# Four experts of 32 places side by side on TensorE, in a two-block kernel with a mixture of 32 experts

**Profiler page.** The page is one execution under the profiler, slowest core; times in us unless marked ns, Lnnn a source line. Parts: engine busy times, 40 slices in busy tenths (PEclk is TensorE's granted clock), DMA queues, the critical chain, the costliest instruction groups (busy, mean ns, idle before and its releaser), DMA issues.

```text
span 945.9 us, 14145 instructions
## 1 busy us (share of the span) xinstructions
PE 916.0 (97%) x5866; PEld 646.5 (68%) x5866; DVE 502.1 (53%) x871; ACT 331.3 (35%) x531; POOL 36.3 (4%) x39
## 2 busy tenths in 40 slices
PE   7999999999999899999999989999999899999997
PEld 6997734443344434444453389989999899999886
DVE  6785612221232312123221189999979977766642
ACT  5832210100111001010101088656686655544541
POOL 1000000000000000000000000124210000000000
PEclk9999999999999989999999999999999999999999
DMA  9997799999999999999999994644225635654301
GB/s 327 402 396 311 301 389 429 427 430 428 430 430 431 429 429 430 431 430 429 430 429 424 420 392 147 248 153 168 96 85 188 258 112 198 228 199 179 134 0 45
DMA packets 28982, 289.45 MB, mean 306 GB/s; under 512 B 3057, under 2 KB 6385, under 8 KB 12401
## 3 DMA queue, kind: packets, MB, share of 16 engines
q1 hardware_dynamic: 28192, 286.91, 74.3%
q10 hardware_dynamic: 720, 1.57, 0.5%
HBM read 287.43 MB, written 1.05 MB: 305 GB/s over the span
## 4 chain that ended last, share of the span: by engine, by line
PE 75%; DVE 11%; SPq 6%; DMA 3%; ACT 2%; issue 2%; DVEq 0%; ACTq 0%
PE ps L279 74%; DVE wl L275 5%; SPq L2326 5%; DMA ring<-in_w_pg 2%; DMA ring<-in_w_in 1%; ACT wh L268 1%; PE ps L1081 1%; DVE arena L1578 1%; DVE arena L393 1%; SPq L2335 1%; DVE arena L611 0%; DVE arena L1971 0%; DVE arena L2042 0%; ACT h_h L1449 0%; DVE arena L1486 0%
## 5 line engine op out<-in xcount | busy, mean ns | idle before, releaser
L279 PE MATMUL ps<-ring,arena 128*64 128x512 f32 x1216 | 340.5, 599 | 3.8 <-issue 3.7
L275 DVE TENSOR_TENSOR wl<-ring,wh 128x1024 fp32r<-128x1024 f32 x150 | 180.2, 1235 | 33.9 <-ACT wh L268 33.8
L279 PEld LDWEIGHTS ps<-ring,arena 128*64 128x64 f32 x1216 | 109.2, 138 | 122.5 <-issue 120.8
L268 ACT ACTIVATE wh<-ring 128x1024 fp32r<-128x1024 f32 x150 | 151.7, 1049 | 45.2 <-PE ps L279 30.7
L279 PE MATMUL ps<-arena 128*64 128x512 f32 (+4 forms) x448 | 157.7, 521 | 2.2 <-DVE arena L1767 1.1
L1186 DVE SCALAR_TENSOR_TENSOR arena<-ps,arena 128x512 f32<-128x512 f32 x16 | 12.0, 751 | 203.2 <-PE ps L279 203.2
L279 PEld LDWEIGHTS ps<-arena 128*64 128x64 f32 (+2 forms) x448 | 54.9, 144 | 88.9 <-issue 82.6
L279 PE MATMUL ps<-up_h,wh 128*128 128x256 f32 x352 | 85.5, 281 | 1.1 <-ACT up_h L2031 1.1
L279 PE MATMUL ps<-up_l,wh 128*128 128x256 f32 x352 | 82.1, 280 | 0.0
L1256 ACT ACTIVATE y_h<-ps 128x512 fp32r<-128x512 f32 x32 | 19.0, 596 | 151.9 <-PE ps L279 151.9
L279 PEld LDWEIGHTS ps<-up_h,wh 128*128 128x128 f32 x352 | 66.3, 188 | 1.3 <-issue 1.3
(11 more groups left out here) (283 smaller groups left out, 1484.8 us busy)
## 6 DMA issues: line engine op xcount, KB each, us to landing
ring<-in_moe SPq DMA_DIRECT2D x69, 2048.0 KB, 23.1
arena<-in_moe SPq DMA_DIRECT2D x17, 2048.0 KB, 23.1
ring<-in_w_in SPq DMA_DIRECT2D x12, 2048.0 KB, 9.4
ring<-in_w_up SPq DMA_DIRECT2D x11, 2048.0 KB, 7.9
ring<-in_moe SPq DMA_DIRECT2D x24, 512.0 KB, 15.2
ring<-in_w_dn SPq DMA_DIRECT2D x5, 2048.0 KB, 7.8
ring<-in_w_out SPq DMA_DIRECT2D x4, 2048.0 KB, 16.0
arena<-in_moe SPq DMA_DIRECT2D x8, 512.0 KB, 14.3
```

The source lines that it names most:

```text
L268: e.activation(wh(i), raw_piece(i), ACT.Copy).then_inc(*hi.up(i))
L275: e.tensor_tensor(wl(i), raw_piece(i), wh(i), SUB).then_inc(*lo.up(i))
L279: return e.matmul(o, l, r, start=first, stop=final, skip_group_check=True)
```

**Old kernel.**

| what | value |
|---|---|
| median of three runs | 947.64 us |
| profiled execution, its time | 947.66 us |
| profiled execution, its span | 945.9 us |
| TensorE busy, granted clock | 97%, 0.996 |
| VectorE, ScalarE, GpSimd busy | 53%, 35%, 4% |
| HBM read, mean rate over the span | 287.43 MB, 305 GB/s |
| mixture of experts, from the first gather to the last scatter | 108.7 to 550.1 us |

**Computes.**

```python
g_logits = (t @ w_group) + b_group
g_w, g_idx = lax.top_k(jax.nn.softmax(g_logits), 1)          # 1 group of 4
e_logits = einsum('td,gde->tge', t, w_router) + b_router
e_val, e_idx = lax.top_k(e_sel, 2)                           # 2 experts of its 8
for g in range(4):
    a = einsum('td,edf->tef', t, w_gate[g])                  # 1024 -> 512
    b = einsum('td,edf->tef', t, w_up[g])
    hid = silu(a) * b * comb[:, g, :, None]
    y = y + einsum('tef,efd->td', hid, w_down[g])            # 512 -> 1024
```

**Change tried.**

1. `CAP` is 32, a step takes `NX` = 4 experts, and there are 8 steps. The four results lie in partitions 0, 32, 64 and 96 of one bank, in four column tiles. A gather still makes 256 columns, now 8 experts x 32 places, once for two steps.
2. A slot no longer holds one matrix of one expert but a quarter of the matrices of four: for g and u two blocks of 128 features ("chunks") of all four experts, for d one block of 128 of all four. The bytes of a slot and of the whole are the same; the host lays the weights out in this way.
3. A slot is free after its quarter of a half step (`gu` and `dn` have a signal for each quarter). The loading in pieces in step with step 0 is gone, and so are the quarters for the last experts. Only the very last chunk comes in two halves.
4. In step 0 the first three parts of half g stand between the parts of gather(0), the fourth behind turn_places, then weigh(0).
5. In the last step alone, spare products follow each chunk: `busy(q, n)` issues n matmuls of 128 x 512 in bank 4, whose results nobody reads (ten after most chunks, three after the third d chunk, five between the halves of the last).
6. The branch `over` reads its weights in four pieces, since they now lie in four slots.

```diff
-CAP = 64
-NP = NE // 2
-NQ = NE // 4
+CAP = 32
+NX = 4
+NP = NE // NX
+NQ = NP // 2
...
-    return [(k, 2 * q + r) for q in range(NP) for k in "gud" for r in range(2)]
+    return [(k, NX * q + t) for q in range(NP) for k in "gud" for t in range(4)]
...
-        gu = sig("gu", [(q, k) for q in range(NP) for k in "gu"])
-        dn = sig("dn", [(q, n) for q in range(NP) for n in range(2)])
+        gu = sig("gu", [(q, k, t) for q in range(NP) for k in "gu" for t in range(4)])
+        dn = sig("dn", [(q, x) for q in range(NP) for x in ("f0", "f1", "f2", 0, 1)])
...
             if name in ("g", "u"):
-                return [gu.at(n // 2, name)]
+                return [gu.at(n // 4, name, n % 4)]
             if name == "d":
-                return [dn.at(n // 2, 1)]
+                return [dn.at(n // 4, ("f0", "f1", "f2", 1)[n % 4])]
...
-                for r in range(2):
-                    x = 2 * q + r
-                    k = mm(e, ps[3][64 * r:64 * r + 64, 0:256], ident[0:NE, x:x + 1].to_broadcast([NE, CAP]), POT[0:NE, :], True,
+                for r in range(NX):
+                    x = NX * q + r
+                    k = mm(e, ps[3][CAP * r:CAP * r + CAP, 0:256], ident[0:NE, x:x + 1].to_broadcast([NE, CAP]), POT[0:NE, :], True,
                            True)
...
+            def busy(q, n):
+
+                if q == NP - 1:
+                    for x in range(n):
+                        mm(e, ps[4][:, :], X1H[:, 0, 0:128], X1H[:, 0, 0:512], True, True)
+
+            def part(q, key, t):
+
+                bk = "gu".index(key)
+                wv = slot(key, NX * q + t).rearrange("p (c r n) -> p c r n", c=2, r=NX)
+                e.wait_ge(*loaded(key, NX * q + t))
+                if bk == 0:
+                    e.wait_ge(*hc_.at(q // 2, t))
+                    if t == 0:
+                        e.wait_ge(*(silu.at(q - 1) if q else pp.at(3)))
+                elif t == 0:
+                    e.wait_ge(*(hid.at(q - 1) if q else rw.at(0)))
+                for c in range(2):
+                    for r in range(NX):
+                        x = CAP * (NX * (q % 2) + r)
+                        k = mm(e, ps[bk][CAP * r:CAP * r + CAP, :], HC[:, 2 * t + c, x:x + CAP], wv[:, c, r, :],
+                               t == 0 and c == 0, t == 3 and c == 1)
+                    if (q, key, t, c) == (ASK, "g", 0, 0):
+                        k.then_inc(*asked.up(0))
+                k.then_inc(*gu.up(q, key, t))
 
             def half(q, key):
...
+                for t in range(4):
+                    part(q, key, t)
+                    if t < 3 or key == "g":
+                        busy(q, 10)
...
             def down(q):
...
                 e.wait_ge(*b4.at(q))
...
+                for f in range(4):
+                    last = q == NP - 1 and f == 3
+                    wv = slot("d", NX * q + f).rearrange("p (n r m) -> p n r m", n=2, r=NX)
+                    e.wait_ge(*((l_lb, 32) if last else loaded("d", NX * q + f)))
+                    for n in range(2):
+                        if f == 0 and q:
+                            e.wait_ge(*acc.at(q - 1, 1 + n))
+                        if last and n:
+                            busy(q, 5)
+                            e.wait_ge(*loaded("d", NX * q + f))
+                        for r in range(NX):
+                            k = mm(e, ps[5 + n][CAP * r:CAP * r + CAP, :], HT[:, f, CAP * r:CAP * r + CAP], wv[:, n, r, :],
+                                   f == 0, f == 3)
+                        if f == 3:
+                            k.then_inc(*dn.up(q, n))
+                    if f < 3:
+                        k.then_inc(*dn.up(q, "f%d" % f))
+                        busy(q, 3 if q == NP - 1 and f == 2 else 10)
...
-            gather(0)
+            for k in range(4):
+                gather(0, k)
+                if k:
+                    part(0, "g", k - 1)
             turn_places()
+            part(0, "g", 3)
+            weigh(0)
             for q in range(NP):
...
-                half(q, "g")
-                if q == 0:
-                    weigh(0)
+                if q:
+                    half(q, "g")
                 half(q, "u")
...
-                if name in ("g", "u", "d") and n == NE - 2:
-                    other = dst, src
-                elif name in ("g", "u", "d") and n == NE - 1:
-                    for x in range(4):
-                        sl = slice(x * 1024, x * 1024 + 1024)
-                        for (a, b), to in ((other, place[i - 1][0]), ((dst, src), k)):
-                            e.dma_start(a[:, sl], b[:, sl]).then_inc(l_quarter[name][x][0] if x < 3 else ring_sem[to], 16)
+                if (name, n) == ("d", NE - 1):
+                    for x in range(2):
+                        sl = slice(x * 2048, x * 2048 + 2048)
+                        e.dma_start(dst[:, sl], src[:, sl]).then_inc(ring_sem[k] if x else l_lb, 16)
...
+        q, t = divmod(x, NX)
+        w = src[k][NX * q:NX * q + NX]
+        if k == "d":
+            w = w.reshape(NX, 4, 128, 2, 512)[:, t].transpose(1, 2, 0, 3)
+        else:
+            w = w.reshape(NX, 4, 2, 128, 512)[:, t].transpose(2, 1, 0, 3)
+        moe[n] = w.reshape(128, SLOT)
```

More of the change, by code:

```diff
@@ L945, in build @@
         POT = A(m + 2560, 256)
-        HC = A(6144, 8, 4 * CAP)
+        HC = A(6144, 8, 2 * NX * CAP)
         assert m + 2816 <= o + 4864
@@ L968, in build @@
         acc = sig("acc", [(q, z) for q in range(NP) for z in range(4)])
-        part = sig("part", [("g", 1), ("g", 3), ("g", 5), ("u", 3)])
-        asked = part.then([0])
+        asked = sig("asked", [0])
         def zb(q, z):
@@ L980, in moe_pe, with gather @@
         def moe_pe(e):
[L981 to L1000, removed]
+            def gather(g, k):
+                if k == 0:
+                    e.wait_ge(*picked.at(g))
+                    if g == 0:
+                        e.wait_ge(*x1_l.at(1, 1))
+                if g == 0 and k == 1:
+                    e.wait_ge(*slots.at(0))
+                    e.wait_ge(*flagged.at(0))
+                if k >= 2:
+                    e.wait_ge(*hc_.at(g, k - 2))
+                elif g:
+                    e.wait_ge(*(sct.at(2 * g - 1) if k else rw.at(2 * g)))
+                for y in range(2):
+                    c = 2 * k + y
+                    for i in range(2):
+                        for v in (X1H, X1L):
+                            z = mm(e, ps[2 + k % 2][:, y * 256:y * 256 + 256], v[:, i, c * 128:c * 128 + 128], SB[:, i, :],
+                                   i == 0 and v is X1H, i == 1 and v is X1L)
+                z.then_inc(*gat.up(g, k))
             def turn_places():
@@ L1036, in places @@
                     weigh(q + 1)
[L1038 to L1043, removed]
-            def half(q, key):
[L1046 to L1053, removed]
-                    if q == 0:
[L1055 to L1074, removed]
-                k.then_inc(*gu.up(q, key))
@@ L1142, in moe_pe @@
                 if q % 2 and q + 1 < NP:
-                    gather((q + 1) // 2)
+                    for k in range(4):
+                        gather((q + 1) // 2, k)
                 down(q)
@@ L1256, in moe_act @@
                     e.activation(parted(q, n)[0][:, :], ps[5 + n][:, :], ACT.Copy).then_inc(*yh.up(q, n))
-        OV = [slot("d", 2 * ASK - 2 + r) for r in range(2)]
+        OV = [slot("d", NX * ASK - 2 + r) for r in range(2)]
         HO = OV[0][:, 0:2048].rearrange("p (c n) -> p c n", c=8)
@@ L1367, in over_act @@
                             e.wait_ge(*ov_in.at("x", 7))
-                        e.dma_start(WG[z], src).then_inc(ov_l[key], 16)
+                        for t in range(4):
+                            src = dr["moe"][moe_at[key, x - x % NX + t]].rearrange("p (c r n) -> p c r n", c=2, r=NX)
+                            e.dma_start(WG[z][:, 2 * t:2 * t + 2, :], src[:, :, x % NX, j * 128:j * 128 + 128]).then_inc(
+                                ov_l[key], 16)
                     e.wait_ge(*ov_gu.at(x, j, 0))
@@ L1380, in over_act @@
                         e.wait_ge(*ov_d.at(x - 1, 7))
-                    e.dma_start(WD, src).then_inc(ov_l["d"], 16)
+                    for f in range(4):
+                        src = dr["moe"][moe_at["d", x - x % NX + f]].rearrange("p (n r m) -> p n r m", n=2, r=NX)
+                        e.dma_start(WD[:, f, :], src[:, j // 4, x % NX, j % 4 * 128:j % 4 * 128 + 128]).then_inc(ov_l["d"], 16)
         XPH, XPL = rounded("ple_h", o + 2560, 8, 256), rounded("ple_l", o + 4608, 8, 256)
@@ L2293, in loads @@
                 dst = view(k)[:, 0:src.shape[1]]
-                if (name, n) in (("d", 2), ("g", 4)):
-                    other = dst, src
-                    continue
-                if (name, n) in (("d", 3), ("g", 5)):
-                    key = "g" if name == "d" else "u"
-                    steps = [x for z, x in part.keys if z == key] + [7]
```

(8 more changed lines are left out.)

63 lines of the change are left out of this document (17 added, 46 removed).

**Predicted.** TensorE and transfers both looked full, but the transfers were taken to end the mixture stage. 947.66 us less 4.6 (hole at its start) less 0.9 (small pieces at its end) gave 942.1 us, range 940.2 to 945.3.

**After the run.** The kernel now needs 0.64% less time.

The changed kernel took 941.28 us (median of five runs, 940.27 to 941.89), the kernel before 947.64 beside it: 0.9936 of it, 95% interval 0.9921 to 0.995. One of the five runs of the kernel before took 1150.8 us and is left out of the ratio. The forecast was 942.1 in a range from 940.2 to 945.3.

A forecast was written before the change was run, and what follows sets the result against it.

The forecast's parts named there:

- The place of the gain: Mixture stage: gain from transfers at its start (4.6 us) and end (0.9 us), none from 430 GB/s in the middle.
- the hole: Start of the mixture, load queue empty while all ten buffers are full: loss falls from 9.3 us, saving 4.6 us.
- The pieces at the end: Last experts' 24 transfers of 512 KB become whole buffers at 430 GB/s: saves 0.9 us, bounds 0 and 1.0.
- The tail after the last weights: From last landing to y_h: half chunk and fewer calls gain 0, as ScalarE's split stands ahead; bounds 0 and 0.9 us.
- The column rule: Skill's 2.38 times throughput for three column tiles: chunk about 2.3 us, not 1.8, making the sum 942.6 us.
- The clock in the middle: Steady mixture stage: TensorE waits for chunks, so much of it runs at 1.2 GHz, at no cost.
- I cost the whole saving at nothing, because the transfers cover it: TensorE's work per four-expert step falls to some 27 us against 58.5 us of transfers; counted as 0.
- Rival 1: Clock falls in the tail during a 2.5 us TensorE wait, costing up to 3.4 us: 944 to 945.5; chance 0.2.
- Rival 2: Last step: spare products make TensorE late, 951 us with two tiles side by side, 973 at half clock; chance 0.06.
- Rivals 3 and 4: First chunk waits for something unseen, 946.5 us, chance 0.06; expert over 32 places takes exact branch, above 1,400, chance 0.02.

The follow-up runs named there:

- e3: Changed kernel with all four parts of the first gather ahead of the first chunk: 943.38 us, 0.9959 of the kernel before.
- e4: Changed kernel with each buffer freed only when its whole half step or whole down projection is done: 949.83 us, 1.0028 of the kernel before.
- e2: Changed kernel with ten spare products behind each chunk in steps 1 to 7, not in the last step alone: 940.94 us.
- e7: Changed kernel with the last step's eleven whole chunks loaded as four pieces of 512 KB each: 942.34 us.
- e10: Changed kernel with the first y_h copy ahead of the split of the next stage's first weight quarter on ScalarE, last step: 941.90 us.
- e9: Kernel of e8 with the down projection's order of before, left half of the columns first, in all steps but the last: 947.96 us.
- e8: Changed kernel with CAP 64, two experts side by side, 16 steps and no spare products, all else of the change kept: 954.96 us.
- after_again: Changed kernel as it is, a further run: 940.62 us, 0.9930 of the kernel before.
- e6: Changed kernel with 20 spare products where there were ten, nine times in the last step: 954.67 us.
- after_third: Changed kernel as it is, another further run: 940.76 us, 0.9924 of the kernel before.
- e5: Changed kernel with the first refill alone cut into two halves, the first issued after four of the first chunk's eight calls: 941.42 us.
- e1: Changed kernel without its 98 spare products: 941.23 us, 0.9941 of the kernel before.

**Why the prediction was right, point by point.**

- **The place of the gain** (the hole, and nothing in the middle): shown by e3, e4 and e2. Predicted loss of the hole after the change 4.7 us, measured 4.6 in one profile (3.8 and 4.3 in the other two); refill predicted at 112.7, measured 112.79 (112.17 and 112.67). Two errors cancel inside the 4.7: it was made of 4.2 us without data and a ramp of 0.5, but data came before 114 already, 197 KB in the microsecond from 113, after some 3 us without, and the three microseconds from 113 to 116 lost 1.5 us.
- **The pieces at the end**, 0.9 us: e7 brought the 420 GB/s back. From 500 on the kernel after runs at 426, which is 0.4 us short of 430 over 39 us, so 0.6 of the 1.0 us came back (0.7 to 0.8 at the 427 and 428 of the other two profiles). The term was a little too large.
- **The tail after the last weights**, 0: right, 16.9 us in both (16.8 and 17.6 in the further profiles, the longer one where the clock fell). The reason given, ScalarE's order, holds for the start of y_h, but e10 shows that it isn't the only brake.
- **The column rule**: the Trainium skill ("TensorE: Matmul & The Clock Gate", section "Measured speedup vs the span model") would have made a chunk 2.3 us, by my estimate from its three tiles. The trace differs and decides: 48 instructions in 5.36 us, a full factor of two over two tiles, and so of four over one if two are two.
- **The clock in the middle**: 0.82 with a busy share of 63%, and free, as said (e2). The rule of the Trainium skill (same page, section on oscillation of the clock) that matmul bursts with waits for DMA between them fall back to the half clock holds here for part of the time.
- **"I cost the whole saving at nothing, because the transfers cover it"** is the step that was incomplete. As a term of the sum it is right: nothing is added by it. But from TensorE being the faster one and meeting the transfers at its end I concluded that only the transfers had to end earlier, as if TensorE had left the path there. It hadn't: the earlier trace rows show it busy for 354 of 360 us, and in e9 transfers that land 2.15 us earlier bring nothing. Both chains ended together, so shorter transfers alone were not enough. With two tiles my 5.6 us would have been near 0 (e9: 947.96). The opposite half, four tiles with the loads as they were, was not run. The same slip is 4 of the 11 us by which e8 missed (947.96 against 944.0 expected); the other 7 are the wait ahead of the scatter, which e9 took out.
- **Rival 1**, the clock in the tail: the mechanism occurs, in five of nine profiles, but I priced it at up to 3.4 us and it costs 0.2 to 0.9. The fall is about half as long there as I assumed (3.4 us against 6.8 in after_again), and the stage behind it is not TensorE's alone: where the clock was kept, TensorE waits 0.90 us for ScalarE ahead of the next stage's first products, and in after_again 0.29, so part of the loss falls into a wait that was there. In e10 it lasted for 6.8 us and cost 2.3.
- **Rival 2**, late spare products: not at ten, which fit; e6 shows the mechanism at twenty, 14 us.
- **Rivals 3 and 4**: the hole shrank as said, and no expert had more than 32 tokens.

**What to carry to other kernels.**

In a stage that runs at the rate of its transfers, a hole in the load queue because all buffers are full moves the end of the whole stage one for one; ask what frees the first buffer, not what frees the average one. Where two engines end a stage together, a saving on one alone can be worth nothing (shown here for the transfers), and a trace that shows both near 100% busy says just that: try the change without the half whose effect you put at nothing before you call that half free. Work that only keeps a clock up should be priced against its absence; here it could be left out.

**What the runs showed of the hardware that I had not expected.**

- Four column tiles of 32 ran at the full factor: 16 instructions of an fp32 product with 512 columns in some 1.75 us, where two tiles take 3.55.
- The clock in the tail differs between runs of the same kernel, and the length of the gap ahead of the scatter doesn't tell which: TensorE kept its clock behind 2.28 us (after, e2), 2.13 (after_third) and 2.12 (e5), and lost it behind 2.11 (after_again), 2.26 (e4), 2.30 (e3), 2.36 (e7) and 2.50 (e1).
- After the hole the transfers need two to three microseconds to reach their rate: 197, 115 and 344 GB/s in the three microseconds from 113 to 116 of the kernel after. Before the change it was 152, 233 and 410 from 116 to 119. With an issue 0.7 us earlier (e5) the microsecond from 113 brought no more than that of the kernel after (188 KB against 197).
